# Seven block products in the down projections of 16 of 22 inner chunks, with sums on GpSimd

### Which function is being tuned?

```python
D_MODEL = 1024
D_FF = 2816                     # 22 inner chunks of 128

def _swiglu(x, w_gu, w_down):
    gate, up = jnp.split(x @ w_gu, 2, axis=-1)
    return (jax.nn.silu(gate) * up) @ w_down

def _layer(x, p, ...):
    h = _layernorm(ALPHA * x + 0.5 * _swiglu(x, p['ffa_w_gu'], p['ffa_w_down']), p['ln1_g'], p['ln1_b'])
    proj = h @ p['w_in']
    ...   # differential attention and RWKV-7 time mixing, concatenated to mix
    h = _layernorm(ALPHA * h + mix, p['ln2_g'], p['ln2_b'])
    y = _layernorm(ALPHA * h + 0.5 * _swiglu(h, p['ffb_w_gu'], p['ffb_w_down']), p['ln3_g'], p['ln3_b'])
    return y, ...
```

### What does the change do?

Groups become 8, 8 and 6 chunks. The down projections of the first two groups are made by `Sevens` too: after the up pairs of a group come four down pairs, each giving two of the eight output chunks from all eight inner chunks of the group, out of seven block products of four chunks. The last group of six stays with `Product`. For the down pairs, sums and differences of the hidden chunks' halves are made (most on GpSimd, those of the eighth chunk on VectorE) and split into high and low. The first down pair of a group is ordered by chunks, so that the newest chunks come last. The sums of weight quarters move from VectorE to GpSimd, for up and down pairs alike, and are written in place into the low weights of the set that the pair will use, so GpSimd waits for that set to be free.

```diff
-GROUPS = (7, 7, 8)
-GROUP_AT = (0, 7, 14)
+GROUPS = (8, 8, 6)
+GROUP_AT = (0, 8, 16)
...
+    LATE_ORDER = (1, 2, 3, 6, 7, 5, 4)
...
+        for q, (n, at) in enumerate(zip(GROUPS, GROUP_AT)):
+            for c in range(max(at, PLAIN[u]), at + n):
+                self.ups[len(self.ups) + len(self.outputs)] = (q, c - at)
+            if q < 2:
+                for i in range(DC // 2):
+                    self.outputs[len(self.ups) + len(self.outputs)] = (q, i)
+        self.pairs = len(self.ups) + len(self.outputs)
...
+        HIDDEN_SUMS_HI = sb("hidden_sums_hi", [P, 2, 3, HALF], f32r, ffn)
+        HIDDEN_SUMS_WHOLE, HIDDEN_SUMS_LO = twins("hidden_sums_lo", [P, 3, 3, HALF], ffn)
+        HSH = [HIDDEN_SUMS_HI[:, 0, :, :], HIDDEN_SUMS_HI[:, 1, :, :], THIRD_SUMS, XH[:, 0:3, HALF:TOK]]
+        HSW, HSL = ([s[:, n, :, :] for n in range(3)] + [x[:, 0:3, HALF:TOK]]
+                    for s, x in ((HIDDEN_SUMS_WHOLE, XL_WHOLE), (HIDDEN_SUMS_LO, XL)))
...
+                        sp.wait_ge(g("summed"), 3 * stage.pair(n) + 3)
...
+            return weights_set(j, WHOLE)[:, 3:7, :]
...
+        def plain_sum_pool(pool, up, u, sv, i, c):
+            pool.wait_ge(acc_free[2 + c], up.set_uses(i, c + 2) + 1)
+            t = 2 * i + c
+            if t == 3:
+                pool.wait_ge(slab_used, sv.slab0)
+            pool.tensor_tensor(HSW[t][:, 0, :], SCR[:, 2 + c, 0:HALF], SCR[:, 2 + c, HALF:TOK],
+                               ALU.subtract).then_inc(g("h_sums"), 1)
...
-        def outer_sums_vector(dve, sv, j):
-
-            dve.wait_ge(raw_ready[sv.raw_slot(j)], sv.raw_count(j))
+        def outer_sums_pool(pool, sv, j):
+            pool.wait_ge(raw_ready[sv.raw_slot(j)], sv.raw_count(j))
+            weights_room(pool, sv, j)
             raw, to = raw_quarters(sv, j), sums_of(sv, j)
-            two = to[:, :, :].rearrange("p (a b) n -> p a b n", b=2)[:, :, 0, :]
-            nc.vector.tensor_tensor(two, raw[:, 0:2, :], raw[:, 3:4, :].broadcast_to([P, 2, 4 * P]), ALU.add).then_inc(g("summed"), 1)
-            dve.wait_ge(g("summed"), 3 * sv.pair(j) + 1)
-            nc.vector.tensor_tensor(to[:, 1, :], to[:, 0, :], raw[:, 1, :], ALU.add).then_inc(g("summed"), 1)
-
-        def whole_sum_vector(dve, sv, j):
-
+            two = to.rearrange("p (a b) n -> p a b n", b=2)[:, :, 0, :]
+            pool.tensor_tensor(two, raw[:, 0:2, :], raw[:, 3:4, :].broadcast_to([P, 2, 4 * P]), ALU.add).then_inc(g("summed"), 1)
+        def second_sum_pool(pool, sv, j):
             raw, to = raw_quarters(sv, j), sums_of(sv, j)
-            dve.wait_ge(g("summed"), 3 * sv.pair(j) + 2)
-            nc.vector.tensor_tensor(to[:, 3, :], to[:, 1, :], raw[:, 2, :], ALU.add).then_inc(g("summed"), 1)
+            pool.wait_ge(g("summed"), 3 * sv.pair(j) + 1)
+            pool.tensor_tensor(to[:, 1, :], to[:, 0, :], raw[:, 1, :], ALU.add).then_inc(g("summed"), 1)
+        def whole_sum_pool(pool, sv, j):
+            raw, to = raw_quarters(sv, j), sums_of(sv, j)
+            pool.wait_ge(g("summed"), 3 * sv.pair(j) + 2)
+            pool.tensor_tensor(to[:, 3, :], to[:, 1, :], raw[:, 2, :], ALU.add).then_inc(g("summed"), 1)
...
+            dve.wait_ge(g("summed"), 3 * sv.pair(j) + 3)
...
+        def hidden_operands(which, t):
+            if which == 7:
+                return [s[:, t, HALF:TOK] for s in (HH, HL)]
+            if which in X_SUM:
+                return [s[t][:, (5, 6, 4).index(which), :] for s in (HSH, HSL)]
+            h, c = (1 if which == 3 else 0), (t if which == 1 else 4 + t)
+            return [s[:, c, HALF * h:HALF * h + HALF] for s in (HH, HL)]
...
+        def first_down_pair_tensor(pe, sv, j):
+            q = sv.outputs[j][0]
+            pe.wait_ge(h_ready, sv.all_chunk(GROUP_AT[q] + 6) + 1)
+            for which in sv.ORDER:
+                pe.wait_ge(g("parts_lo"), part_done(sv, j, PART_OF[which]))
+                bank_drained(pe, sv, j, which)
+                if which in X_SUM:
+                    pe.wait_ge(g("h_sums_lo"), sv.sums_of(q, 1))
+                product_tensor(pe, sv, j, which, hidden_operands, range(2))
+            pe.wait_ge(g("h_sums_lo"), sv.sums_of(q, 2))
+            for which in sv.ORDER:
+                product_tensor(pe, sv, j, which, hidden_operands, (2,))
+            for which in sv.LATE_ORDER:
+                if which == 2:
+                    pe.wait_ge(h_ready, sv.all_chunk(GROUP_AT[q] + 7) + 1)
+                if which == 6:
+                    pe.wait_ge(g("h_sums_lo"), sv.sums_of(q, 3))
+                product_tensor(pe, sv, j, which, hidden_operands, (3,)).then_inc(g("product"), 1)
+        def down_pair_tensor(pe, sv, j):
+            for which in sv.ORDER:
+                pe.wait_ge(g("parts_lo"), part_done(sv, j, PART_OF[which]))
+                bank_drained(pe, sv, j, which)
+                product_tensor(pe, sv, j, which, hidden_operands).then_inc(g("product"), 1)
...
+        def added_vector(dve, sv, j):
+            q, i = sv.outputs[j]
+            dve.wait_ge(g("combined"), combined_at(sv, j, "gates"))
+            for n, (parts, by) in enumerate(((scratch(j, FIRST, 2), ALU.add), (scratch(j, THIRD, 2, 3), ALU.subtract))):
+                y = halves(Y[:, 2 * i + n, :])
+                if q:
+                    ins = nc.vector.tensor_tensor(y, y, parts, by)
+                else:
+                    ins = nc.vector.scalar_tensor_tensor(out=y, in0=y, scalar=2 * ALPHA, in1=parts, op0=ALU.mult, op1=by)
+            ins.then_inc(g("combined"), 1)
...
+        def hidden_sum_pool(pool, sv, j):
+            q, slot = sv.ups[j]
+            pool.wait_ge(g("combined"), combined_at(sv, j, "hidden"))
+            hidden_room(pool, sv, j)
+            pool.tensor_tensor(HSW[slot][:, 0, :], scratch(j, FIRST), scratch(j, END), ALU.subtract).then_inc(g("h_sums"), 1)
+        def hidden_sums_pool(pool, sv, j):
+            c, t = sv.chunk(j), sv.ups[j][1] - 4
+            sums, other = HSW[t], HL_WHOLE[:, t, HALF:TOK]
+            pool.wait_ge(g("combined"), combined_at(sv, j, "hidden"))
+            pool.tensor_tensor(sums[:, 1, :], sums[:, 0, :], scratch(j, END), ALU.add).then_inc(g("h_sums"), 1)
+            pool.tensor_tensor(other, scratch(j, END), other, ALU.subtract).then_inc(g("h_sums"), 1)
+            pool.wait_ge(g("h_sums"), sv.sums_count(c, 0))
+            pool.tensor_tensor(sums[:, 2, :], sums[:, 1, :], scratch(j, FIRST), ALU.subtract).then_inc(g("h_sums"), 1)
+        def hidden_sums_vector(dve, sv, j):
+            q = sv.ups[j][0]
+            sums, other = HSW[3], HL_WHOLE[:, 3, HALF:TOK]
+            dve.wait_ge(g("h_sums"), sv.sums_count(GROUP_AT[q] + 3))
+            dve.wait_ge(g("combined"), combined_at(sv, j, "hidden"))
+            nc.vector.tensor_tensor(sums[:, 1, :], sums[:, 0, :], scratch(j, END), ALU.add).then_inc(g("h_sums_late"), 1)
+            nc.vector.tensor_tensor(other, scratch(j, END), other, ALU.subtract).then_inc(g("h_sums_late"), 1)
+            dve.wait_ge(g("h_sums_late"), sv.late_count(q, 0))
+            nc.vector.tensor_tensor(sums[:, 2, :], sums[:, 1, :], scratch(j, FIRST), ALU.subtract).then_inc(g("h_sums_late"), 1)
+        def hidden_sums_high(act, sv, j):
+            q, slot = sv.ups[j]
+            t = slot - 4
+            if t == 3:
+                act.wait_ge(g("h_sums_late"), sv.late_count(q, 2))
+            else:
+                act.wait_ge(g("h_sums"), sv.sums_count(sv.chunk(j), 2))
+            nc.scalar.activation(HSH[t], HSW[t], ACT.Copy)
+            nc.scalar.activation(HH[:, t, HALF:TOK], HL_WHOLE[:, t, HALF:TOK], ACT.Copy).then_inc(g("h_sums_hi"), 1)
+        def hidden_sums_low(dve, sv, j):
+            q, slot = sv.ups[j]
+            t = slot - 4
+            dve.wait_ge(g("h_sums_hi"), sv.sums_of(q, t))
+            nc.vector.tensor_tensor(HSL[t], HSW[t], HSH[t].bitcast(f32), ALU.subtract)
+            nc.vector.tensor_tensor(HL[:, t, HALF:TOK], HL_WHOLE[:, t, HALF:TOK], HH[:, t, HALF:TOK].bitcast(f32),
+                                    ALU.subtract).then_inc(g("h_sums_lo"), 1)
...
+                late = sv.first_down(j)
...
+                    hidden_high(act, sv, j - 1)
+                    hidden_sums_high(act, sv, j - 1)
...
+        def first_down_pair_vector(dve, sv, j):
+            gates_vector(dve, sv, j - 1)
+            hidden_sums_low(dve, sv, j - 2)
+            hidden_vector(dve, sv, j - 1)
+            hidden_sums_vector(dve, sv, j - 1)
+            hidden_low(dve, sv, j - 1)
+            outer_low(dve, sv, j + 1)
+            hidden_sums_low(dve, sv, j - 1)
+            sums_low(dve, sv, j + 1, "first")
+            second_vector(dve, sv, j)
+            third_vector(dve, sv, j)
+            ends_vector(dve, sv, j)
+            sums_low(dve, sv, j + 1, "last")
...
+        def feed_forward_pool(pool, up, u, sv):
+            for c in range(2):
+                plain_sum_pool(pool, up, u, sv, 0, c)
+            outer_sums_pool(pool, sv, 0)
```

(186 more changed lines are left out.)

237 lines of the change are left out of this document (104 added, 133 removed).

### Where does the old version spend its time?

One profiled execution on the slowest core, in us unless ns is written; L12 is line 12 of the kernel. 1 busy time (PEld: TensorE's weight loads), 2 busy tenths in 40 slices (PEclk: granted clock), 3 DMA queues, 4 the chain that ended last, 5 costly groups with the idle time before them and its releaser, 6 DMA issues.

```text
span 1212.0 us, 29018 instructions
## 1 busy us (share of the span) xinstructions
PE 1180.2 (97%) x12282; PEld 1064.8 (88%) x12282; DVE 819.3 (68%) x1155; ACT 512.3 (42%) x794; POOL 90.4 (7%) x89
## 2 busy tenths in 40 slices
PE   9999999999999999999989999999999999999996
PEld 8999999999998988886556445798999999999995
DVE  5875795699557653454665653787885797579754
ACT  5432442244233864443543434334642343244323
POOL 0000000000020210001450111020000000000021
PEclk9999999999999999999999999999999999999998
DMA  6223223233313667647765998642223232323211
GB/s 222 96 90 135 87 100 110 93 106 106 101 51 117 254 242 235 235 157 223 234 221 168 315 319 277 223 176 71 86 81 111 94 105 89 135 76 107 97 36 71
DMA packets 56723, 177.35 MB, mean 146 GB/s; under 512 B 7186, under 2 KB 7443, under 8 KB 47251
## 3 DMA queue, kind: packets, MB, share of 16 engines
q1 hardware_dynamic: 53426, 169.48, 40.9%
q10 hardware_dynamic: 3168, 6.02, 1.5%
HBM read 164.64 MB, written 10.83 MB: 145 GB/s over the span
## 4 chain that ended last, share of the span: by engine, by line
PE 90%; DVE 5%; ACT 2%; issue 1%; DMA 1%; SPq 0%; DVEq 0%
PE banks L388 37%; PE banks L593 30%; PE banks L1296 3%; PE banks L2106 2%; PE banks L2036 2%; PE banks L411 2%; PE banks L1043 2%; PE banks L2288 1%; PE banks L2334 1%; PE banks L1589 1%; PE banks L2184 1%; PE banks L908 1%; PE banks L2409 1%; DVE weights_lo L367 1%; PE banks L2278 1%
## 5 line engine op out<-in xcount | busy, mean ns | idle before, releaser
L367 DVE TENSOR_TENSOR weights_lo<-weights_raw,weights_hi 128x1024 fp32r<-128x1024 f32 (+1 forms) x90 | 106.8, 1196 | 98.3 <-ACT weights_hi L359 97.7
L359 ACT ACTIVATE weights_hi<-weights_raw 128x1024 fp32r<-128x1024 f32 (+1 forms) x90 | 90.8, 1018 | 164.5 <-PE banks L388 142.8
L388 PE MATMUL banks<-hidden_hi,weights_hi 128*128 128x260 f32 x576 | 116.3, 283 | 0.0
L388 PE MATMUL banks<-hidden_hi,weights_lo 128*128 128x260 f32 x576 | 115.5, 282 | 0.0
L388 PE MATMUL banks<-hidden_lo,weights_hi 128*128 128x260 f32 x576 | 115.5, 282 | 0.0
L388 PE MATMUL banks<-x_hi,weights_hi 128*128 128x260 f32 x544 | 111.2, 285 | 0.1
L388 PE MATMUL banks<-x_hi,weights_lo 128*128 128x260 f32 x544 | 109.5, 283 | 0.0
L388 PE MATMUL banks<-x_lo,weights_hi 128*128 128x260 f32 x544 | 109.3, 283 | 0.0
L388 PEld LDWEIGHTS banks<-x_hi,weights_hi 128*128 128x128 f32 x544 | 83.7, 188 | 12.7 <-issue 11.7
L593 PE MATMUL banks<-x_sums_hi,more_weights_hi 128*128 128x260 f32 x320 | 90.6, 283 | 0.0
L593 PE MATMUL banks<-x_sums_hi,more_weights_lo 128*128 128x260 f32 x320 | 90.5, 283 | 0.0
(11 more groups left out here) (409 smaller groups left out, 3008.3 us busy)
## 6 DMA issues: line engine op xcount, KB each, us to landing
cache_pages<-in_cache_k SPq DMA_DIRECT2D x128, 256.0 KB, 3.7
weights_raw<-in_gate_up_b SPq DMA_DIRECT2D x22, 1024.0 KB, 4.7
weights_raw<-in_gate_up_a SPq DMA_DIRECT2D x21, 1024.0 KB, 4.8
cache_pages<-in_cache_v SPq DMA_DIRECT2D x56, 256.0 KB, 3.9
weights_raw<-in_w_in SPq DMA_DIRECT2D x13, 1024.0 KB, 5.4
projected<-in_cache_v SPq DMA_DIRECT2D x48, 256.0 KB, 3.7
weights_raw<-in_down_a SPq DMA_DIRECT2D x8, 896.0 KB, 4.6
weights_raw<-in_down_b SPq DMA_DIRECT2D x8, 896.0 KB, 4.6
```

Of the source, the lines that this page charges most:

```text
L359: nc.scalar.activation(WH[pr.slot(i, k)][:, 0:nk, :], RAW[slot][:, 0:nk, P * (k % 2):P * (k % 2) + P], ACT.Copy).then_inc(split_hi, 1)
L367: nc.vector.tensor_tensor(WL[pr.slot(i, k)][:, 0:nk, :], RAW[slot][:, 0:nk, P * (k % 2):P * (k % 2) + P], WH[pr.slot(i, k)][:, 0:nk, :].bi ...
L388: mm = nc.tensor.matmul(acc[s][:, a, 0:HALF], w[slot][:, t, :], x[:, k0 + t, HALF * a:HALF * a + HALF], start=begins and t == tiles[0] and ...
```

### What were the times without the change?

| what | value |
| --- | --- |
| measured time | 1212.16 us |
| span of the profiled execution | 1212.0 us |
| TensorE matmul busy | 1180.2 us (97%), 12282 matmuls |
| TensorE weight load busy | 1064.8 us (88%), overlapped |
| VectorE busy | 819.3 us (68%) |
| ScalarE busy | 512.3 us (42%) |
| GpSimd busy | 90.4 us (7%) |
| chain that ended last | TensorE 90%, VectorE 5%, ScalarE 2% |

### What was expected?

The prediction took TensorE to bound the kernel where the change acts. From 1212.2 us it took 54.3 us for matmuls that go and added 1 us for waits, giving 1159 us, in a range of 1154 to 1171.

### What happened to the run time?

The edit cost 4.6% of the run time.

The changed kernel takes 1267.2 us (median of 4 runs, 1265.3 to 1269.0) against 1211.0 us before. The ratio is 1.0464, with an interval of 1.0446 to 1.0482: 4.6% slower, where a faster kernel was forecast.

A forecast was written before the change was run, and what follows sets the result against it.

The forecast's parts named there:

- The bound before, and the matmuls that go: In the feed forwards, TensorE is busy every microsecond and bounds the kernel; 16 x 12 = 192 matmuls go.
- Their price: Each of the 192 matmuls that go in the feed forwards was priced at 283 ns, 54.3 us in all.
- The time for the work beside TensorE: A pair lasts 23.8 us on TensorE; GpSimd's sums and the splits after them should end well before that.
- GpSimd's own lengths: Per pair, GpSimd's weight sums take 5.1 us and hidden sums up to 2.6 us; about 10 us at the slower rate.
- The handovers from up to down projections: First down pair of four groups: gating, sums, splits within about 18 us; 1 us of waits, including the two beginnings.
- The way to a slower kernel: GpSimd's sums, started once the set is free, delay splits: 2 us in each of 52 pairs, 1262 us; slower: chance 0.02.

### Why was the prediction wrong?

It forecast 1159 us, and the kernel took 1267.2 us, from 1211.0 us before (ratio 1.0464).

**The main cause.** GpSimd and VectorE block each other, and the prediction put that at nothing: it let GpSimd's sums run beside VectorE's work as if neither would lengthen the other. While one of GpSimd's sums runs, a VectorE instruction with both operands in SBUF stands still, and the other way round. A pair is one step of the scheme, seven block products or 84 matmuls, and there are 52 of them. The changed kernel puts three GpSimd sums of weight quarters, 1.8 to 3.2 us each on the mean, beside every pair. VectorE's split of 128x1024 grew from 1217 to 1861 ns, its gating product from 696 to 1418 ns, and VectorE came to be busy 97% of the block pairs (193.6 of 200 us, the time in which it stands still included), with TensorE waiting 49.9 us in all for its splits. With the weight sums left out the kernel took 1195.0 us (ratio 0.985). With the same sums made on GpSimd but read by nobody it took 1262.3 us (1.0415): 5.65%, some 68 us, for sums that no instruction of VectorE or ScalarE waits for. With fills instead, which read nothing, GpSimd was busy 132 of 200 us and the kernel took 1198.5 us in one run; the two lengths were 1232 and 694 ns.

The Trainium skill, SBUF — State Buffer, section Who interferes with whom, states this rule: VectorE with two inputs in SBUF contends with a GpSimd instruction that reads SBUF, not with one that only writes, and the second to issue is fully blocked until the first is done. The trace agrees in each part: a split of 1.22 us that started at 203.09 us, beside a GpSimd sum that ended at 204.87 us, ended at 205.95 us; a combining instruction with one operand in PSUM took 959 ns against 967 before; and with the fills the lengths were those of the kernel without weight sums (1233 and 695 ns). That it is the reading which blocks, and not the adding, which the fills leave out as well, rests on this page; the runs alone do not part the two.

**The bound before, and the matmuls that go: right.** TensorE did bound the feed forwards before (busy 200 of 200 us), and exactly 192 matmuls went. Without the weight sums the kernel did become faster (1195.0 us).

**Their price: wrong by a factor of 2.4.** The prediction took the profile's mean length of a matmul, 283 ns, and got 54.3 us. That length overlaps with the next matmuls. Starts lie 0.12 us apart, and the stretch of before from 200 to 330 us, in which TensorE never stops, has 1087 matmuls in 130 us, 119.6 ns each. So 192 of them are worth 23.0 us. Measured without the weight sums: 1.5%, about 18 us. The Trainium skill, Perfetto Trace Analysis, section Tensor Engine Instruction (MATMUL, LD_WEIGHTS), says that the end of a matmul in a profile is estimated from the instruction's size and an SBUF delay. In this trace the length given so is 283 ns and the pace 119.6 ns.

**The time for the work beside TensorE: wrong by the same slip.** A pair was taken to last 23.8 us. It lasts 84 x 119.6 ns = 10.0 us, and in the run without the sums VectorE needed 8.0 us of it (159.0 of 200 us busy). Of a pair of 23.8 us that would have left two thirds free; of 10.0 us it leaves a fifth. The prediction had the splits behind GpSimd's three sums "over well before the pair ends", but the sums alone take 7.5 us of the 10. And the blocking adds 968.4 - 815.0 = 153.4 us to VectorE's busy time, about 3 us a pair, which is more than what was left. 8.0 + 3.0 = 11.0 us is near the 11.3 us that a pair took on the mean in the first feed forward (26 pairs, whose combining instruction L787 starts at 68.5 us in the first and at 351.4 us in the last).

**GpSimd's own lengths: right where nothing blocks them.** The weight sums of a pair were put at 5.1 us together. The shortest of each kind in the trace, 2.40, 1.30 and 1.30 us, make 5.0 us; on the mean the three took 7.5 us. The excess is GpSimd's share of the blocking.

**The handovers from up to down projections: mis-sized, through the same blocking.** There are four of them, and 1 us was allowed for all waits there. TensorE waited 9.6 and 7.8 us for VectorE's splits of the hidden chunks and of their sums; without the weight sums such waits are not among TensorE's longest, of which the first is 2.8 us.

**The way to a slower kernel.** The prediction gave 0.02 to a slower kernel and named as the strongest way GpSimd's sums that begin late and hold up the splits, at 2 us a pair and 1262 us in all. It named the right engines, and its nearly right time is luck: the 2 us a pair was an assumption, added to a gain of 54.3 us that was not there. Its mechanism, waiting for late sums, was worth only about 0.5%: the ratio was 1.0464 with the waits and 1.0415 when nobody waits for the sums.

**Why undoing one part is not enough.** With the sums back on VectorE, at unblocked lengths, the kernel took 1228.4 us (ratio 1.0128). VectorE was busy 97% of the block pairs again, now with more instructions (241 in 200 us against 176), and a pair took 10.8 us. The kernel before had plain down projections after every group, in which VectorE was idle for over a third (17.7 of 28 us busy in 180 to 208 us); now block pairs follow on block pairs. That this loss of slack is the whole of the 1.3% was not shown by a run of its own.

### What carries over to other kernels?

Take TensorE's price of a matmul from the count in a stretch in which it is never idle, not from the mean length of one; and hold the other engines' work of a stage against that pace. An idle GpSimd is no free place for elementwise work on SBUF next to a VectorE that combines two SBUF tensors most of the time: here 5.0 us of sums a pair on GpSimd cost VectorE 3 us and GpSimd itself 2.5 us more. Before trading matmuls for elementwise work, add up the elementwise engine over the stage that loses its slack, since that slack may be what carries the neighbouring stage.

### What did the runs show of the hardware?

- VectorE with two operands in SBUF and GpSimd's sums, which read SBUF, take turns by whole instructions: a 0.70 us product took 1.77 to 1.79 us in all 24 cases in which a GpSimd sum was running at its start, and 0.69 to 0.70 us in the 12 others; a 1.30 us sum on GpSimd took 2.69 us. With one operand of VectorE in PSUM (959 ns against 967), or with a GpSimd that only writes (1232 ns against 1233 without the weight sums), nothing is lost.
- TensorE's records of 128x128 by 260 columns are 283 ns long and start 120 ns apart, so that its busy time shows neither its pace nor small delays: it was 1181.6 us in the changed kernel, with 192 matmuls fewer, and 1180.2 us before. In 200 us of the first feed forward the count fell by 13% (1672 to 1452), the busy time by 9.5% (200.0 to 180.95 us).
- Without the weight sums the gain stays about 5 us short of the 23 us that the matmuls' count gives; where these went was not traced.
